# Delta rule: the values' convolution moved from transposed banks to token rows and HBM

**Profile.** The page is one execution under the profiler, slowest core; times in us unless marked ns, Lnnn a source line. Parts: engine busy times, 40 slices in busy tenths (PEclk is TensorE's granted clock), DMA queues, the critical chain, the costliest instruction groups (busy, mean ns, idle before and its releaser), DMA issues.

```text
span 2356.4 us, 28332 instructions
## 1 busy us (share of the span) xinstructions
PE 2344.4 (99%) x11368; PEld 1928.0 (82%) x11368; DVE 1431.4 (61%) x1708; ACT 1179.5 (50%) x1688; POOL 259.5 (11%) x344
## 2 busy tenths in 40 slices
PE   9999999999999999999999999999999999999998
PEld 7888888888888888888888777788888888888887
DVE  6656665675666555665865556476455555457775
ACT  6544454454445444555645455465444444445664
POOL 0063005306300530000000010000000000000000
PEclk9999999999999999999999999999999999999999
DMA  7565457546545754666674454466655655555554
GB/s 223 188 187 169 145 179 191 167 145 185 169 145 179 190 169 162 230 205 202 209 240 161 158 166 145 142 206 221 192 185 188 191 193 181 195 195 190 190 193 142
DMA packets 241425, 430.80 MB, mean 183 GB/s; under 512 B 32276, under 2 KB 36637, under 8 KB 241294
## 3 DMA queue, kind: packets, MB, share of 16 engines
q1 hardware_dynamic: 228240, 413.45, 54.9%
q10 hardware_dynamic: 13054, 15.54, 2.1%
HBM read 423.66 MB, written 5.29 MB: 182 GB/s over the span
## 4 chain that ended last, share of the span: by engine, by line
PE 99%; ACT 0%; issue 0%; DVE 0%; ACTq 0%; POOLq 0%; POOL 0%; DVEq 0%
PE gemm L1352 30%; PE gemm L1354 30%; PE gemm L1353 30%; PE side L944 3%; PE side L1042 1%; PE side L1275 1%; PE side L1290 0%; PE side L1314 0%; PE side L1101 0%; PE side L1046 0%; PE side L1244 0%; PE side L1158 0%; PE side L1149 0%; PE side L1087 0%; PE side L1067 0%
## 5 line engine op out<-in xcount | busy, mean ns | idle before, releaser
L1779 DVE TENSOR_TENSOR weight_lo<-weight_raw,weight_hi 128x1024 fp32r<-128x1024 f32 x776 | 964.5, 1247 | 732.7 <-ACT weight_hi L1380 730.7
L1380 ACT ACTIVATE weight_hi<-weight_raw 128x1024 fp32r<-128x1024 f32 x780 | 821.1, 1056 | 849.1 <-PE gemm L1354 818.9
L1352 PE MATMUL gemm<-weight_hi,x_hi 128*128 128x512 f32 x2368 | 937.8, 396 | 0.3 <-DVE weight_lo L1779 0.3
L1354 PE MATMUL gemm<-weight_hi,x_lo 128*128 128x512 f32 x2368 | 922.8, 390 | 0.0
L1353 PE MATMUL gemm<-weight_lo,x_hi 128*128 128x512 f32 x2368 | 922.0, 389 | 0.0
L1352 PEld LDWEIGHTS gemm<-weight_hi,x_hi 128*128 128x128 f32 x2368 | 444.7, 188 | 97.6 <-issue 8.6
L1354 PEld LDWEIGHTS gemm<-weight_hi,x_lo 128*128 128x128 f32 x2368 | 444.4, 188 | 94.1
L1353 PEld LDWEIGHTS gemm<-weight_lo,x_hi 128*128 128x128 f32 x2368 | 445.0, 188 | 88.8 <-issue 0.5
L1352 PE MATMUL gemm<-weight_hi,lhs_hi 128*128 128x512 f32 x736 | 287.1, 390 | 0.0
L1354 PE MATMUL gemm<-weight_hi,lhs_lo 128*128 128x512 f32 x736 | 286.4, 389 | 0.0
L1353 PE MATMUL gemm<-weight_lo,lhs_hi 128*128 128x512 f32 x736 | 286.3, 389 | 0.0
(11 more groups left out here) (200 smaller groups left out, 1018.9 us busy)
## 6 DMA issues: line engine op xcount, KB each, us to landing
weight_raw<-in_w_in_dram SPq DMA_DIRECT2D x206, 1024.0 KB, 5.1
weight_raw<-in_w_out_dram SPq DMA_DIRECT2D x48, 1024.0 KB, 5.1
weight_raw<-in_w_gate_dram SPq DMA_DIRECT2D x44, 1024.0 KB, 5.1
weight_raw<-in_w_up_dram SPq DMA_DIRECT2D x44, 1024.0 KB, 5.2
weight_raw<-in_w_down_dram SPq DMA_DIRECT2D x44, 1024.0 KB, 5.0
arena<-rel_line ACTq DMA_DIRECT2D x8, 384.0 KB, 6.2
weight_raw<-in_w_in_dram SPq DMA_DIRECT2D x4, 512.0 KB, 6.8
arena<-delta_blocks ACTq DMA_DIRECT2D x16, 128.0 KB, 5.2
```

The source lines that it names most:

```text
L1352: e.matmul(pair[i][:, :], xh[:, s], wh, start=first, stop=False)
L1354: m = e.matmul(pair[i][:, :], xl[:, s], wh, start=False, stop=last)
L1380: return e.activation(o, i, ACT.Copy, scale=scale)
L1779: return e.tensor_tensor(o, x, y, op)
```

**Old kernel.**

| what | before |
|---|---|
| time, median of 3 runs | 2358.68 us |
| profiled execution: its time, its span | 2358.32 us, 2356.4 us |
| TensorE busy (chain that ended last: share of TensorE) | 2344.4 us (99%) |
| VectorE, ScalarE, GpSimd busy | 1431.4, 1179.5, 259.5 us |
| transposes of line 944 | 646 instructions, mean 273 ns |
| low halves on VectorE (128x1024), x776 | mean 1247 ns; idle before, waiting for the high half: 730.7 us |
| high halves on ScalarE (128x1024), x780 | mean 1056 ns; idle before, waiting for the matmuls: 818.9 us |
| loads of weights, 1 MB, median from issue to landing | 5.1 us |
| granted TensorE clock, every slice | 9 (90% or more of full speed) |

**Task.**

```python
def _causal_conv_silu(x, w):
    kw = w.shape[0]
    s = x.shape[1]
    xp = jnp.pad(x, ((0, 0), (kw - 1, 0), (0, 0)))
    y = sum(w[j].astype(jnp.float32) * xp[:, j:j + s] for j in range(kw))
    return jax.nn.silu(y)
...
    qkv = _causal_conv_silu(dn_qkv, dn_conv_w)
    dq, dk_, dv_ = jnp.split(qkv, 3, axis=-1)
...
    rhs = jnp.concatenate([vc * bc[..., None], kc * (bc * jnp.exp(gam))[..., None]], axis=-1)
```

**Patch.** The values of the delta rule stay with tokens on partitions throughout. Their evicted projection is written to HBM behind three zero rows (`vout`, 0.5 MB a group) and read back three times, shifted by one, two and three tokens (`vshift`, 0.5 MB each); the four taps' rows are read broadcast to all partitions in two loads (`vrows`, 0.5 MB in SBUF each). GpSimd multiplies each shifted copy by its tap; VectorE multiplies the unshifted one and makes the three sums (`vtap`). SiLU is as before, with its tanh at a later slot, and one VectorE operation then multiplies by beta in place (`dv`). The 16 transposes a group, their banks' evictions and the block `bv` are gone. Keys and queries are convolved as before. The DMAs are issued from ScalarE's queue.

```diff
+    def token_conv(g, slot):
+        put(slot, "kept", f"dv{g}")
+        put(slot + 1, "vout", g)
+        put(slot + 4, "vrows", g, 1)
+        put(slot + 7, "vshift", g, 1)
+        put(slot + 8, "vtap", g, 0)
+        put(slot + 10, "vrows", g, 0)
+        put(slot + 11, "vtap", g, 1)
+        for z in (2, 3):
+            put(slot + 7 + 3 * z, "vshift", g, z)
+            put(slot + 11 + 3 * z, "vtap", g, z)
+        put(slot + 21, "convsilu", f"dv{g}")
+
     for key in ("dk0",):
         kept_conv(key, END[key])
     s = END["gates"]
     put(s, "gate0"), put(s + 1, "gate1"), put(s + 2, "gate2"), put(s + 5, "fsum")
     put(s + 4, "rel0"), put(s + 7, "rel1")
     for g in range(4):
-        for key in (f"dk{g}", f"dq{g}", f"dv{g}"):
+        for key in (f"dk{g}", f"dq{g}"):
             if key != "dk0":
                 kept_conv(key, END[key])
+        token_conv(g, END[f"dv{g}"])
...
-        put(s + 36, "dv", g, 0), put(s + 36, "dv", g, 1)
+        put(s + 36, "dv", g)
...
+    s_dram = nc.dram_tensor("before_convolution", (4, CONV - 1 + T, NC), F32, kind="Internal").ap()
...
+    def tap_row(g, j):
+        r = CONV - 1 - j
+        return part(blk("taps", g, r // 2), r % 2)
...
-        def dv(g, i):
-            w.wait_ge(*at("dve:convsilu", f"dv{g}"))
-            p, y = open_bank("dv", g, i), blk("y", f"dv{g}")
-            for h in range(HB):
-                m = turn(p[:, h * P:(h + 1) * P], y[:, h * T + i * P:h * T + (i + 1) * P])
-            m.then_inc(sem("pe:dv"))
-
         def apply_U(g, i, p):
-            U, bv = heads(blk("U", g), i), heads(blk("bv", g), i)
+            U, bv = heads(blk("U", g), i), heads(blk("y", f"dv{g}"), i)
...
             if n == 6:
+                load(s_dram[:, 0:CONV - 1, :].rearrange("g r n -> r g n"), over(xfer[0:CONV - 1, 0:NC], 1, 4), "dma:zero_rows")
...
+        def vrows(g, z):
+            c = 2 * DN_W + g * NC
+            load(claim("taps", g, z).rearrange("p (j n) -> p j n", j=2),
+                 a["dn_conv_w"][0, 2 * z:2 * z + 2, c:c + NC].unsqueeze(0).broadcast_to([P, 2, NC]), f"dma:vrows{z}")
+
+        def vout(g):
+            w.wait_ge(*at("act:kept", f"dv{g}"))
+            w.wait_ge(*at("dve:kept", f"dv{g}"))
+            load(s_dram[g, CONV - 1:CONV - 1 + T, :].rearrange("(t p) n -> p t n", p=P),
+                 by_tile(blk("raw", f"dv{g}")), "dma:vout")
+
+        def vshift(g, j):
+            w.wait_ge(*at("dma:vout", g))
+            w.wait_ge(sem("dma:zero_rows"), 16)
+            load(by_tile(claim("shifted", g, j)),
+                 s_dram[g, CONV - 1 - j:CONV - 1 - j + T, :].rearrange("(t p) n -> p t n", p=P), f"dma:vshift{j}")
+
         def convsilu(key):
             th = claim("th", key)
-            w.wait_ge(*at("dve:convtap", key, 2))
+            if kind_of(key) == "dv":
+                w.wait_ge(*at("dve:vtap", number_of(key), CONV - 1))
+            else:
+                w.wait_ge(*at("dve:convtap", key, 2))
...
+        def vtap(g, z):
+            y = claim("y", f"dv{g}") if z == 0 else blk("y", f"dv{g}")
+            if z == 0:
+                w.wait_ge(*at("dma:vrows1", g))
+                w.wait_ge(*at("act:kept", f"dv{g}"))
+                w.wait_ge(*at("dve:kept", f"dv{g}"))
+                tt(by_tile(y), by_tile(blk("raw", f"dv{g}")), over(tap_row(g, 0), 1, NT), ALU.mult).then_inc(sem("dve:vtap"))
+            else:
+                w.wait_ge(*at("dve:vtap", g, z - 1))
+                w.wait_ge(*at("pool:vtap", g, z))
+                tt(y, y, blk("shifted", g, z), ALU.add).then_inc(sem("dve:vtap"))
...
-        def dv(g, i):
-            bv, hb = claim("bv", g), stat(NT * HB, "hb", g)
-            w.wait_ge(*at("pe:dv", g, i))
-            tt(heads(bv, i), by_head(bank("dv", g, i)), over(hb[:, i * HB:(i + 1) * HB], 2, P), ALU.mult
-               ).then_inc(sem("dve:dv"))
+        def dv(g):
+            y, hb = units(blk("y", f"dv{g}")), stat(NT * HB, "hb", g)
+            w.wait_ge(*at("dve:convsilu", f"dv{g}"))
+            w.wait_ge(*at("dve:dss:ck", g))
+            tt(y, y, over(hb, 2, P), ALU.mult).then_inc(sem("dve:dv"))
 
         def dbu(g):
-            b = part(blk("bv", g), 1)
-            w.wait_ge(*at("dve:dv", g, 1))
+            b = part(blk("y", f"dv{g}"), 1)
+            w.wait_ge(*at("dve:dv", g))
             w.wait_ge(*at("pe:dbu", g))
...
+        def vtap(g, z):
+            if z == 0:
+                return
+            S = by_tile(blk("shifted", g, z))
+            w.wait_ge(*at(f"dma:vrows{1 if z == 1 else 0}", g))
+            w.wait_ge(*at(f"dma:vshift{z}", g))
+            tt(S, S, over(tap_row(g, z), 1, NT), ALU.mult).then_inc(sem("pool:vtap"))
```

More of the change, by code:

```diff
@@ L379 @@
     "scalars": ("gate0", "gate1", "gate2", "fsum", "rel0", "rel1"),
-    "conv": ("convturn", "convtap", "convsilu"),
+    "conv": ("convturn", "convtap", "convsilu"), "vconv": ("vrows", "vout", "vshift", "vtap"),
     "delta": ("dnorm", "dss", "drhs", "ddecay", "dmask", "dsc", "dinv", "dT", "dX", "dY", "dv", "du0",
@@ L401 @@
 for _engine, _names in {
-        "pe": "cols0 cols xturn gate1 fsum rel1 convturn dnorm dsc dX dv du0 dbu du1 do dout chan mdec mscore "
+        "pe": "cols0 cols xturn gate1 fsum rel1 convturn dnorm dsc dX du0 dbu du1 do dout chan mdec mscore "
               "mturn mnum mout ggate2 gsum gscore gkend gstate go gout alog aturn apv fturn",
@@ L405 @@
                "ggabs ggexp ggln gkend gsq gout aexp aturn apv fturn",
-        "dve": "cols xturn kept silu gate0 gate2 fsum rel0 rel1 convtap convsilu dsc dT dX dv dbu do "
+        "dve": "cols xturn kept silu gate0 gate2 fsum rel0 rel1 vtap convtap convsilu dsc dT dX dv dbu do "
                "dgate mdec mm mden mgate mgated yb yhalf ya yres x1w gload ggate0 ggate2 ggate3 gscore ggated anorm res2 res4 fact "
                "fturn fweight",
-        "pool": "nscale dss drhs dmask donorm dgate mrhs msq gsq anorm tail"}.items():
+        "pool": "nscale vtap dss drhs dmask donorm dgate mrhs msq gsq anorm tail"}.items():
     for _name in _names.split():
@@ L414, in signals @@
 def signals(engine, name, args, part):
+    if name == "vtap" and engine == "pool":
+        return args[1] > 0
     if name == "apv" and engine == "act":
@@ L449, in block_table @@
             n = number_of(key) if key not in ("gq", "gk") else 0
-            last = {"dk": ("pe:convturn", key, 2), "dq": ("pe:convturn", key, 2), "dv": ("pe:convturn", key, 2),
+            last = {"dk": ("pe:convturn", key, 2), "dq": ("pe:convturn", key, 2),
                     "mv": ("pe:mnum", n), "gv": ("pe:go", n), "av": ("pe:apv", n, 3)}
-            live(("raw", key), ("kept", key), last.get(kind, ("pe:chan", key, 2)))
+            if kind == "dv":
+                live(("raw", key), ("kept", key), ("dve:vtap", n, 0), ("dma:vout", n))
+                live(("y", key), ("vtap", n, 0), ("pe:du1", n))
+                for z in range(1, CONV):
+                    live(("shifted", n, z), ("vshift", n, z), ("dve:vtap", n, z))
+                for z in range(2):
+                    live(("taps", n, z), ("vrows", n, z), ("dve:vtap", n, 1 if z else 3))
+            else:
+                live(("raw", key), ("kept", key), last.get(kind, ("pe:chan", key, 2)))
+        if kind in ("dk", "dq"):
+            live(("y", key), ("convtap", key, 0), ("pe:dsc", n, 5))
         if kind in ("dk", "dq", "dv"):
-            live(("y", key), ("convtap", key, 0), ("pe:dv", n, 1) if kind == "dv" else ("pe:dsc", n, 5))
             live(("th", key), ("convsilu", key), ("dve:convsilu", key))
@@ L477, in block_table @@
         live(("X", g), ("dinv", g), ("pe:dY", g, 128))
-        live(("bv", g), ("dv", g, 0), ("pe:du1", g))
         live(("u", g), ("du0", g), ("pe:do", g, 1))
@@ L525, in bank_table @@
     same = {"cols0": "dve", "cols": "dve", "fsum": "dve", "rel1": "dve", "dnorm": "act", "dsc": "dve",
-            "dX": "dve", "dv": "dve", "du0": "act", "dbu": "dve", "du1": "act", "do": "dve", "dout": "act",
+            "dX": "dve", "du0": "act", "dbu": "dve", "du1": "act", "do": "dve", "dout": "act",
             "chan": "act", "mdec": "dve", "mturn": "act", "mout": "act", "gscore": "dve",
@@ L669, in at @@
         return sem(signal), ORDINAL[(signal,) + args]
-    DMAS = {"dma:rel0": 32, "dma:rel1": 16, "dma:gload": 96, "dma:const2": 16,
+    DMAS = {"dma:vrows0": 16, "dma:vrows1": 16, "dma:vshift1": 16, "dma:vshift2": 16, "dma:vshift3": 16, "dma:vout": 16, "dma:rel0": 32, "dma:rel1": 16, "dma:gload": 96, "dma:const2": 16,
             "dma:cout": 16, "dma:cin": 16, "dma:nout": 128, "dma:nin": 64, "dma:unit": 16, "dma:tout": 64, "dma:tin": 64}
@@ L1105, in du0 @@
             w.wait_ge(*at("dve:dY", g, P))
-            w.wait_ge(*at("dve:dv", g, 0))
+            w.wait_ge(*at("dve:dv", g))
             apply_U(g, 0, open_bank("du0", g)).then_inc(sem("pe:du0"))
@@ L1360, in tensor_program @@
```

(8 more changed lines are left out.)

**Predicted.** The prediction took TensorE as the bound, busy for all 70.00 us of a delta rule stretch. It summed 2358.7 - 7.0 for the transposes + 0.6 for the delayed slot = 2352.3 us, between 2350.4 and 2357.5.

**Effect.** The edit cost 0.62% of the run time.

The changed kernel takes 2373.82 us (median of 6 runs, 2371.32 to 2375.24) against 2358.54 us before in the same rounds: a ratio of 1.0062, with a 95% interval from 1.0052 to 1.0071. It is 15.3 us slower; 2352.3 us had been forecast.

What follows compares the result with a forecast made beforehand.

Steps and rivals of the forecast that it cites:

- What leaves TensorE leaves the time, 7.0 us for 64 transposes: On TensorE in the delta rule: eight groups of 8 transposes removed, about 0.88 us a group, save 7.0 us.
- No wait for weights from the added transfers: Weight loads land in 5.1 us and start well ahead, so about 3 MB of added transfers a group cause no wait.
- the 0.83 that had been estimated: DMA share with the added transfers, 60 GB/s beside 163 GB/s at a share of 0.61: estimated at about 0.83.
- VectorE trades about equal work: On VectorE, work added and work removed by the change were taken as about equal; no time was put on it.
- I put the loss there at 0 to 1 us a group: Slot behind GpSimd's decays' mask: a product and VectorE's sum delay the scores' evictions, costing 0 to 1 us a group.
- leave the slot behind the mask 3.5 us late: VectorE leaves the slot with the scores' evictions about 2.3 + 1.2 us later than before, behind GpSimd's product and its own sum.
- The way to a slower kernel that was named, 12 us lost by late low halves: Delayed slot uses VectorE's whole lead; low halves 3 us late each group: 12 lost against 7.0 gained, 2363.7 us; slower 0.08.
- the lead counted at one slot as if it were full: At the delayed slot VectorE leads TensorE by three half slots, less the high and low halves' 1.06 + 1.25 us.

**Why the prediction was wrong.**

The main cause: GpSimd's three products with the taps, about 2.4 us each where nothing held them up, made VectorE late, and GpSimd itself, at two places where little or no lead was left, and TensorE waited some 16 us for low halves. With these products cut to 8 columns and every transfer, sum and wait left in place the kernel took 2352.99 us instead of 2373.82; with the products whole, but the first product and its sum three half slots later and the inverse's write and reload three half slots later in groups 0 and 2, it took 2353.33.

**What leaves TensorE leaves the time, 7.0 us for 64 transposes: nearly right.** The turns in front of the convolution cost 0.88 us a group, as read, and the turns back 0.84 (in group 0, from the start of the side matmuls ahead of them to the second plain matmul behind them there were 2.25 us before, and 1.41 without the turns). That makes 6.9 us. With the two moves just named 5.6 us came through, beside new waits of 1.4 and 0.2 us. In the changed kernel the gain is outweighed by about 22 us: 16 us of waits, an estimated 3 us of refilling the pipeline behind them and 3.4 us of a slower clock.

**No wait for weights from the added transfers: right.** The loads of weights landed in 5.1 us before and after, and with all transfers in place the kernel can run at 2353 us. GpSimd did wait for the shifted copies, 5.8 us in all. The busy share of the DMA engines in the 70 us stretch of group 1 came to 0.64, not to the 0.83 that had been estimated.

**"VectorE trades about equal work": nearly right.** Its busy time rose from 1431.4 to 1457.0 us, and 15.2 us of that are low halves that took longer (964.5 us in all before, 979.7 after).

**"I put the loss there at 0 to 1 us a group", as the only loss in the sum: this is the step that failed.** "There" was the slot behind the decays' mask; around it TensorE waited 0.31 us in one group and not at all in the others. Two other places, which the sum put at nothing, cost about 22 us.

The first place is the first product with a tap, of which the prediction only said that it takes about 2.3 us. It stands right behind the step of GpSimd in which VectorE, too, waits for the scales of keys and queries. When GpSimd goes on, it starts the product at once, and VectorE's two operations on 8 columns, behind it by 0.07 us, finish only with it: 2.43 us in place of 1.07 (the first of them 2.36, the second 0.16). VectorE had just idled 2.95 us and had little lead left there: the low half came 1.2 us later than before, and TensorE waited about 0.93 us, twice in each group. Moving the product and its sum alone gave back 9.4 us. The Trainium skill (SBUF — State Buffer, "Who interferes with whom") says that a `tensor_scalar` of VectorE and an instruction of GpSimd can contend for the port pair that they share, and that whichever comes second fully blocks until the first is done. The trace agrees: the ends are 123.82 and 123.72, and the same operations took 0.24 us when GpSimd's instruction was short.

The second place is where the delay comes out that the prediction did see, on a path that it didn't follow. It expected VectorE to leave the slot behind the mask 3.5 us late; with those waits of 0.93 us ahead of it gone, VectorE's evictions of the scores there began 3.3 us later than before (145.04 against 141.77). VectorE's late slot made a low half late; SyncE, in order, held back a load of weights and behind it the store of the blocks to invert by 6.5 us (155.45 against 148.91), of which 4.7 us were left when the waits of 0.93 us were gone (153.57). GpSimd's own steps ahead of the inverse were late by nearly as much, behind the products and a wait for VectorE: it idled 1.10 us for the blocks where it had idled 10.00. The inverse began 6.6 us later. ScalarE's program has its reload, and a wait for it, ahead of further high halves; it stood still for 10.76 us in place of 5.86, and TensorE waited 4.1 us, some 65 us after the cause. This happened in groups 0 and 2 alone: there the reload stands six half slots earlier than in groups 1 and 3. Moving the write and the reload in those two groups gave back 11.7 us, although every product and the store of the blocks stayed where they were. That the second product is the larger part of this delay is shown: with it cut to 8 columns the two long waits fell to 1.07 and 1.34 us. The third product's part is read from traces; no run cut it alone.

**The way to a slower kernel that was named, 12 us lost by late low halves: the right kind, the wrong places, and about half the size.** Slower by over 0.2% was given 0.08, with the lead counted at one slot as if it were full. It had been used up at one place by a wait on GpSimd, at the other by a wait for the inverse on its way through HBM, and both waits stand in the profile of before: VectorE's 2.95 us for GpSimd at the scales, and ScalarE's 5.86 us ahead of the reload.

**What to carry to other kernels.**

An engine's busy share says nothing of its lead at one place: before adding to VectorE or GpSimd, look up where the engines that feed TensorE already idle for another engine or for a transfer, since there the lead may be spent. A product on an idle GpSimd is not free for VectorE: here two operations that took 0.24 us beside a short instruction took 2.43 us beside a product of 2.40. And follow a delay beyond its slot through the in-order queues, GpSimd's own included, up to the next wait that stands ahead of the critical engine's feed; here it came out some 65 us later.

**What the runs showed of the hardware.**

Two VectorE operations on 8 columns took 0.24, 1.07 or 2.43 us, as GpSimd's instruction beside them took 0.20, about 1.0 or 2.40 us. A 128x1024 low half took 1.22 us alone and 2.50 us where GpSimd's third product ran beside it. It went the other way too: a low half that started at 125.67, 0.02 us ahead of a GpSimd product on 512 columns, took its 1.22 us, and the product took 2.09 us where the two like it just before took 1.04 each.

After the two waits of 4.08 and 4.21 us in the changed kernel TensorE's granted clock was 0.5 of full, the 1.2 GHz level, for about 3.5 us (0.56 and 0.51 over windows of 3.5 us, matmuls 0.43 us apart in place of 0.23), which cost some 1.7 us more than the wait itself. With the first product and its sum moved it was low for longer behind a wait of 3.95 us: 0.50 and 0.74 over two such windows, some 2.7 us. After the waits of 0.9 us it stayed at 1.00, as it did after 1.07 and 1.34 us with the second product cut, so one long wait cost more than its share of the same sum of short ones.
